# Experts of a mixture: the rows of y are stored from ScalarE's DMA queue instead of GpSimd's

## What was changed

The four stores of each expert, and the wait for the last of them, move from GpSimd's program to ScalarE's. ScalarE issues them behind its own copy of y, when VectorE's copy is done too; the semaphores that count the landed stores get names of their own and are no longer among those that are shared with other stages and cleared by GpSimd. GpSimd keeps the gathers. The stores themselves, their sizes, patterns and order, are as before.

```diff
-        s = held.enter_context(signals(nc, "x_in0 ... y_high y_out0 y_out1", core.soft))
+        s = held.enter_context(signals(nc, "x_in0 ... y_high y_stored0 y_stored1", core.soft))
...
                 for e in range(E):
-                    r = e % 2
                     if e + 2 < E:
                         pool.wait_ge(x_turned, e + 1)
                         gather(e + 2)
-                    pool.wait_ge(y_low, e + 1)
-                    pool.wait_ge(y_high, e + 1)
-                    for j in range(QUARTERS):
-                        pool.dma_start(y_blocks[e, j], ys[strip(j), r, :, :]).then_inc(y_out[r], 16)
-                for r in range(2):
-                    pool.wait_ge(y_out[r], 16 * QUARTERS * E // 2)
...
                     if e >= 2:
-                        act.wait_ge(y_out[e % 2], 16 * QUARTERS * (e // 2))
+                        act.wait_ge(y_stored[e % 2], 16 * QUARTERS * (e // 2))
                     act.activation(ys[:, e % 2, 2, :], ps[:, Y + 1, 0:DQ], ACT.Copy).then_inc(y_high, 1)
+                    act.wait_ge(y_low, e + 1)
+                    act.wait_ge(y_high, e + 1)
+                    for j in range(QUARTERS):
+                        act.dma_start(y_blocks[e, j], ys[strip(j), e % 2, :, :]).then_inc(y_stored[e % 2], 16)
+                for r in range(2):
+                    act.wait_ge(y_stored[r], 16 * QUARTERS * E // 2)
...
                     if e >= 2:
-                        dve.wait_ge(y_out[e % 2], 16 * QUARTERS * (e // 2))
+                        dve.wait_ge(y_stored[e % 2], 16 * QUARTERS * (e // 2))
                     dve.tensor_copy(ys[:, e % 2, 0:2, :].rearrange("p g c -> p (g c)"), ps[:, Y, :]).then_inc(y_low, 1)
```

More of the change, by code:

```diff
@@ L834, in experts @@
         ys = sb("y_out_rows", [P, 2, GROUPS, DQ])
-        s = held.enter_context(signals(nc, "x_in0 x_in1 x_turned x_low x_high gu_sum silu_done h_ready h_turned hT_ready y_sum y_low y_high y_out0 y_out1", core.soft))
-        x_in0, x_in1, x_turned, x_low, x_high, gu_sum, silu_done, h_ready, h_turned, hT_ready, y_sum, y_low, y_high, y_out0, y_out1 = s
-        x_in, y_out = [x_in0, x_in1], [y_out0, y_out1]
+        s = held.enter_context(signals(nc, "x_in0 x_in1 x_turned x_low x_high gu_sum silu_done h_ready h_turned hT_ready y_sum y_low y_high y_stored0 y_stored1", core.soft))
+        x_in0, x_in1, x_turned, x_low, x_high, gu_sum, silu_done, h_ready, h_turned, hT_ready, y_sum, y_low, y_high, y_stored0, y_stored1 = s
+        x_in, y_stored = [x_in0, x_in1], [y_stored0, y_stored1]
         strip = lambda j: slice(ROWS * j, ROWS * (j + 1))
```

## What the kernel has to compute

```python
def hier_moe(h, w_grp, b_grp, w_exp, b_exp, w_gate, w_up, w_down):
    ...
    buf = jnp.zeros((cap, d), h.dtype).at[dest].set(h[token_of])
    ...
    def expert_block(args):
        xb, e = args
        return (jax.nn.silu(xb @ w_gate[e]) * (xb @ w_up[e])) @ w_down[e]

    out = lax.map(expert_block, (buf.reshape(n_blocks, MOE_BLOCK, d), block_expert)).reshape(cap, d)
    y = jnp.zeros((n_assign, d), h.dtype).at[order].set(out[dest]).reshape(n_tok, TOP_K, d)
    return jnp.einsum('tk,tkd->td', weights, y)
```

## Baseline

| | us |
|---|---|
| time, median of 3 runs (lowest to highest) | 4519.39 (4518.64 to 4523.71) |
| the profiled execution's own time | 4529.52 |
| its span in the trace | 4527.7 |
| PE busy | 3775.3 (83%) |
| DVE busy | 1255.0 (28%) |
| ACT busy | 777.2 (17%) |
| POOL busy | 617.6 (14%) |
| POOL, 256 stores of y (line 866), mean 559 ns | 141.0 |
| SyncE's DMA queue q1, 602.54 MB, share of 16 engines | 37.0% |
| GpSimd's DMA queue q0, 73.25 MB, share of 16 engines | 5.0% |
| ScalarE's DMA queue q10, 14.81 MB, share of 16 engines | 0.9% |

### One profiled run, no edit

The page is one execution under the profiler, slowest core; times in us unless marked ns, Lnnn a source line. Parts: engine busy times, 40 slices in busy tenths (PEclk is TensorE's granted clock), DMA queues, the critical chain, the costliest instruction groups (busy, mean ns, idle before and its releaser), DMA issues. The chain is left out here.

```text
span 4527.7 us, 102783 instructions
## 1 busy us (share of the span) xinstructions
PE 3775.3 (83%) x45908; PEld 2400.6 (53%) x45908; DVE 1255.0 (28%) x2935; ACT 777.2 (17%) x1775; POOL 617.6 (14%) x792
## 2 busy tenths in 40 slices
PE   4999986999985289878888887789999739997787
PEld 2455535555552135467777775445555414564464
DVE  2140123111110530055545554421111120232153
ACT  1011001000000100133433331100000010231142
POOL 0000000111110100054444441011111010000000
PEclk7999996999997589889999997789999869758999
DMA  7731106999985332100000002279999633101100
GB/s 280 281 140 37 70 30 238 381 381 375 372 303 184 108 86 85 59 14 20 27 17 17 17 6 101 103 287 380 379 371 375 225 104 101 57 1 48 37 38 24
DMA packets 297853, 697.12 MB, mean 154 GB/s; under 512 B 26509, under 2 KB 49517, under 8 KB 296780
## 3 DMA queue, kind: packets, MB, share of 16 engines
q1 hardware_dynamic: 263268, 602.54, 37.0%
q0 software_dynamic: 26192, 73.25, 5.0%
q10 hardware_dynamic: 7960, 14.81, 0.9%
HBM read 636.40 MB, written 54.14 MB: 153 GB/s over the span
## 5 line engine op out<-in xcount | busy, mean ns | idle before, releaser
L886 PE MATMUL banks<-w_gate_up_ring,x_turned 128*32 128x256 f32 x12288 | 700.8, 384 | 63.5 <-DMA w_gate_up_ring<-in_moe_w_up_dram 62.0
L886 PEld LDWEIGHTS banks<-w_gate_up_ring,x_turned 128*32 128x32 f32 x12288 | 435.6, 111 | 302.7 <-issue 94.4
L904 PE MATMUL banks<-w_down_ring,hidden_turned 128*32 128x256 f32 x6144 | 344.8, 380 | 0.0
L962 DVE TENSOR_TENSOR hidden<-silu_gate,banks 128x128 f32<-128x128 f32 x192 | 55.3, 288 | 807.1 <-ACT silu_gate L942 807.1
L866 POOL DMA_DIRECT2D y_rows<-y_out_rows x256 | 141.0, 559 | 986.6 <-ACT y_out_rows L948 949.5
L904 PEld LDWEIGHTS banks<-w_down_ring,hidden_turned 128*32 128x32 f32 x6144 | 193.7, 110 | 128.0 <-issue 0.2
L337 PE MATMUL banks<-const_cols,h_tokens 128*128 128x128 f32 x240 | 55.0, 409 | 214.7 <-DVE h_tokens L310 143.6
L1883 DVE TENSOR_TENSOR inverse_both_ways<-banks,inverse_both_ways 128x512 f32<-128x512 f32 (+1 forms) x240 | 152.2, 637 | 255.3 <-PE banks L1792 254.4
L854 POOL DMA_INDIRECT x_rows<-h_rows,cell_index x64 | 62.7, 979 | 919.8 <-POOLq L42 893.6
L456 PE MATMUL banks<-gmlp_weights,h_turned_gmlp 128*128 128x512 f32 x384 | 173.3, 606 | 13.1 <-DMA gmlp_weights<-in_ga_w_in_dram 13.1
L1781 PE MATMUL banks<-inverse_both_ways,l_quarters 64*64 64x64 f32 x3840 | 150.7, 225 | 29.6 <-POOL inverse_both_ways L1965 21.7
(11 more groups left out here) (452 smaller groups left out, 5530.1 us busy)
## 6 DMA issues: line engine op xcount, KB each, us to landing
w_gate_up_ring<-in_moe_w_gate_dram SPq DMA_DIRECT2D x68, 2048.0 KB, 20.7
w_gate_up_ring<-in_moe_w_up_dram SPq DMA_DIRECT2D x68, 2048.0 KB, 25.0
w_down_ring<-in_moe_w_down_dram SPq DMA_DIRECT2D x68, 2048.0 KB, 22.6
u_channels<-in_ada_w_dram SPq DMA_DIRECT2D x40, 1024.0 KB, 7.0
y_rows<-y_out_rows POOLq DMA_DIRECT2D x256, 96.0 KB, 5.4
gmlp_weights<-in_ga_w_in_dram SPq DMA_DIRECT2D x8, 2048.0 KB, 8.1
ab_weights<-in_ab_w_in_dram SPq DMA_DIRECT2D x6, 2048.0 KB, 8.6
ada_first<-in_ada_w_dram SPq DMA_DIRECT2D x2, 4096.0 KB, 18.3
```

The costliest lines, as they stand in the source:

```text
L886: last = pe.matmul(ps[strip(j), GU + g, 0:2 * FQ].rearrange("p (a c) -> p a c", a=2), xT[:, e % 2, k, strip(g)], wgu[:, e % 2, :, k, j * F ...
L904: last = pe.matmul(ps[strip(j), Y + g // 2, (g % 2) * DQ:(g % 2 + 1) * DQ], hT[:, g, strip(k)], wd[:, e % 2, k, j * DQ:(j + 1) * DQ], star ...
```

## A guess before measuring

The prediction took the DMA engines to bound the expert stages. From 4519 us it took off 2 us for the layers' ends and half of 6 us for cheaper stores: 4514 us, range 4494 to 4528 us.

## Measured

The kernel needs nearly the same time, 0.27% less.

| | before | after |
|---|---|---|
| time, median (lowest to highest), 9 runs each | 4527.75 (4518.64 to 4531.46) | 4515.41 (4505.01 to 4520.61) |
| ratio to before, 95% interval | | 0.9973 (0.9962 to 0.9985) |
| span of the profiled execution | 4527.7 | 4517.6 |
| DVE / ACT busy | 1255.0 / 777.2 | 1255.6 / 776.9 |
| POOL busy | 617.6 | 472.5 |

The kernel became 0.27% faster, some 12 us, with an interval of 7 to 17 us. The first three runs of before had been at the low end of its range: their median, 4519.39 us, lies some 8 us under that of all nine. So the forecast time of 4514 us is met, but the gain, forecast as 5 us from that lower start, was not.

What follows compares the result with a forecast made beforehand.

Steps and rivals of the forecast that it cites:

- The DMA engines set the pace in the stage: In the two expert stages the 16 DMA engines are full: weight queue 90.8% of their time, GpSimd's queue 12.3%.
- ScalarE has room for the issues: Four issues, 1.3 us in all, fit ScalarE's 4.29 us idle between its copy of y and the next SiLU.
- The gathers come earlier and that gains nothing: GpSimd's gathers start earlier in the expert stages, but the buffers they fill are read an expert later.
- The end of each layer saves 0.9 us, 2 us in all: On the path only each layer's last stores are saved, about 0.9 us, 2 us for both layers.
- Stores cost the DMA engines less on ScalarE's queue: In the expert stages a stored byte may cost the engines less on the new queue; half of 6 us was taken.
- the 6 us: Saving over 1060 us of expert stages if GpSimd's stores, half its queue's bytes, ran at the weight queue's rate.
- The larger sum considered, 24 us: Saving in all from store costs alone: 1.66 us an expert on GpSimd, 1.29 us on a hardware queue; 4495 us.
- The way to a slower end: Stores cut into 1 KB pieces at 0.105 us each: 64 experts lose 85 us, 4600 us; slower had chance 0.17.
- within 0.2%: Whole kernel's time stays within 0.2% of before: chance 0.55, against 0.28 for faster by over 0.2%.

## Afterwards

### Why the forecast met the time and missed the source

**Main cause, as measured.** The gain lies in the gap behind each expert stage, which fell from 10.15 and 10.08 us to 6.01 and 5.82 us, 8.4 us in all. Three quarters of that is one instruction: GpSimd's DRAIN, an instruction that each engine runs at the end of a block of the program. GpSimd's took 3.16 us; before, it stood behind the last stores, and now it runs earlier, beside the last experts. Counted from the start of ScalarE's last copy of y in layer 0, the last issue ends at 3.1 us before and 2.2 us after, the landing is seen at 4.8 and 3.7 us, the DRAIN that closes the block ends at 8.2 and 4.0 us, and the next stage's first copy begins at 10.15 and 6.01 us. So the gap's 4.14 us are 0.9 us of issue, 0.2 us of landing and 3.1 us of DRAIN. With only the last expert's stores moved the gaps were 5.95 and 5.75 us; with all but the last expert's moved they were 10.17 and 10.13 us and the time was that of the kernel before (ratio 1.0004, 0.9995 to 1.0013). With every store on GpSimd and only the wait for the last ones moved to SyncE, they were 8.39 and 8.35 us.

**The DMA engines set the pace in the stage.** Borne out: the share of time they are busy is 0.99 in both expert stages, before and after, and the stages take 598 to 602 us either way. TensorE is close behind: it is busy for 564 of the 599 us of the first stage, and its matmuls for gate and up waited 62 us for weights in the two stages together.

**ScalarE has room for the issues.** Right, though an issue was dearer than forecast: 0.456 us in the median where 0.33 us was taken from another stage, and 2.0 us on the mean, up to 2.9 us, for four where 1.3 us was forecast. Around 1012 us of the trace ScalarE stood idle for 3.07 us between its copy of y and the next SiLU, issues included, and that SiLU was started by TensorE.

**The gathers come earlier and that gains nothing.** Right: after the change, the gather at 1006.66 us began as soon as TensorE had turned x, 5.5 us ahead of that expert's copy of y on ScalarE instead of behind its stores, while TensorE's waits for gathered rows are the same 13 us in both traces.

**The end of each layer saves 0.9 us, 2 us in all.** This is the step that failed: it measured 4.2 us a layer, 8.4 us in all. The issues do end 0.9 us sooner, but by luck: the forecast took four issues as 0.9 us shorter, while in the gap of layer 0 they were 0.4 us shorter (2.16 and 1.77 us) and began 0.5 us sooner behind the copy of y (0.96 and 0.47 us after its start). And the forecast stopped at the issue, and left out what the block does between the landing and the next stage's first instruction. The trace of the kernel before shows that interval in GpSimd's first copy of the next loop, ahead of which GpSimd stood idle for 6.97 us behind its last store, with a landing of only 2.4 us to explain it:

```profile
3583.72 0.18 POOL L1016 COPY lanes_b<-cell_index 96x1 int32 x1 [6.97 <-POOLq L42]
```

**Stores cost the DMA engines less on ScalarE's queue.** The forecast took 3 us for this, half of the 6 us that the mean rate of SyncE's weight queue would save. No run shows this term: the expert stages became no shorter (598.95 and 599.25 us before, 598.10 and 601.84 us after). In 440 us of the first stage, stores and gathers took 57.2 us on each of the 16 engines for 18.10 MB after and 54.1 us for 18.16 MB before; alone, 1 KB of store took 68 ns from ScalarE's queue and 69 ns from GpSimd's. The larger sum considered, 24 us, came from another transfer's 512 B pieces at 27 ns, a rate that these stores don't reach. The 6 us charged stores of 1 KB pieces at the rate of a queue whose mean packet has 2.4 KB (146.73 MB in 60644), and counted 1060 us of expert stages where the two last 1198 us.

**The way to a slower end.** The forecast named 4600 us for the case that ScalarE's queue cuts the stores into 1 KB pieces and each costs what a mean weight packet does, 0.105 us. The premise held: 384 packets of 1 KB for the last four stores. The price did not: 26.4 us on each of the 16 engines for 10311 packets of stores, in the same 440 us, is 0.041 us a packet under load, and stores and gathers together took 57.2 us where they had taken 54.1 us.

**The time.** Forecast 4514 us, measured 4515.41 us; but the gain was forecast as 5 us and measured as 12 us (7 to 17 us), and "within 0.2%" had the largest chance where 0.27% came out. That the time was met is luck: 3 of the forecast's 5 us are shown by no run, 6.4 us of the gap were left out, and the sum started from 4519 us, where nine runs gave 4527.75 us. The 8.4 us of the gaps lie within the interval. What may be left, up to 9 us by the interval, is not shown to be anything: the stretch between the two expert stages, which no kernel here changed, took from 1600.96 to 1612.67 us in six single profiles, so single traces can't find it.

The Trainium skill, on the page "DMA: Bandwidth & Descriptors", section "Specifications", gives a first-byte latency of about 1 us for a DMA from GpSimd and about 0.6 us for one from ScalarE or SyncE. The traces agree in the difference: with nothing beside them the same stores landed 2.4 us after the issue from GpSimd and 2.0 us from ScalarE. In the gap, from the end of the last issue to the landing, it was 0.2 us of the 4.1 us gained.

### What to carry to other kernels

Before moving a DMA from one queue to another, look at where the queue's engine stands at the end of the block: an idle stretch between the last landing and the next stage's first instruction is time on the path, and the DRAIN that ends last in it names the engine that holds the block. Try to keep GpSimd's stores away from the end of a block, or to give the wait for them to another engine: here the first took 4.2 us from each gap of 10 us, and moving the wait alone 1.7 us. A change to all 64 experts can have its whole shown gain in the last one of each layer, so the cheapest test is to move the last one alone.

### What was not expected of the hardware

- GpSimd's DRAIN at the end of the expert stage's block took 3.16 us behind four of its own stores that had already landed: 3.00 us when it stored for the last expert alone, 2.75 us when it stored one strip of it, 2.8 us when its last stores were an expert earlier. ScalarE's DRAIN took 8 ns behind the same stores. Why GpSimd's takes so long is not shown, and not every one does: in a later stage of the same trace, behind six loads of parameters that had landed, it took 0.55 us (line 1188). The Trainium skill, on the page "VectorE: DVE Perf Modes", section "The DRAIN you can't avoid", describes DRAINs of about 12 ns on all five engines, which come from a kernel's preamble and postamble. At the end of this block, ScalarE's and SyncE's are of that size where the engine itself had waited for the landing (8 and 7 ns), and GpSimd's behind the same wait is some 260 times as long.
- Three 1 KB pieces that lie together in one partition appear as one 3 KB packet when GpSimd stores them (128 for the last four stores, beside 64 of under 512 B) and as three when ScalarE does (384). The engines' time for the 393 KB was 26.5 and 26.2 us.
- One store's issue on ScalarE took from 0.322 to 1.680 us, 0.456 us in the median, beside SyncE's weight loads, where ten other issues from ScalarE, ahead of the expert stages, took 0.326 to 0.375 us. What held the longer ones is not shown.
